# Another order of the 64 places in an expert's block of tokens

## The chip, the cores and the metric

The kernel runs on one core of a Trainium2 chip, the other cores idle. The metric is the device time of one execution in microseconds (us), the median over several executions. Sixteen DMA engines serve the core; "SP" is the queue that issues plain transfers, "POOL" the engine that issues the indirect ones (a list of row numbers instead of an address).

## The reference

The reference is a network of two layers. Each layer is a mixer (not touched here) and a mixture of experts over 64 experts, of which every token takes 8:

```python
scores = jax.nn.sigmoid(tf @ router_w)
_, idx = lax.top_k(scores + router_bias, TOP_K)          # TOP_K = 8, N_EXPERTS = 64
gate = jnp.take_along_axis(scores, idx, axis=1)
gate = ROUTED_SCALE * gate / jnp.sum(gate, -1, keepdims=True)
...
hb = jax.nn.silu(xb @ w1[e]) * (xb @ w3[e])              # for the tokens xb of expert e
acc = acc.at[tok].add((hb @ w2[e]) * g[:, None])
...
return acc[:n_tok] + shared                              # shared: the same form, for every token
```

Layer 0 has 512 tokens (4096 choices), layer 1 has 256 (2048 choices). All is float32; a token has 1024 values, an expert 256 hidden ones and 3 MB of weights.

How many tokens each expert gets follows from the inputs. Counted by running the reference's router on its own inputs, in the order of the experts 0 to 63:

- layer 0: 60 84 39 13 68 38 78 23 57 85 33 48 74 23 9 81 18 124 49 37 42 44 43 42 72 36 23 176 6 139 76 55 28 168 131 63 35 239 142 19 15 34 50 70 94 79 104 96 71 95 99 37 32 81 59 44 38 54 68 24 83 21 96 32
- layer 1: 65 42 3 38 140 5 29 6 60 19 3 10 30 26 103 55 8 68 13 42 42 15 15 10 54 75 28 24 11 18 27 3 35 18 29 72 7 42 4 19 31 20 27 3 41 5 1 33 27 40 29 43 25 8 26 24 3 67 68 24 33 38 62 57

## The kernel before

An expert's tokens are cut into blocks of 64 places. An expert with n tokens has ceil(n / 64) blocks: full ones, and a last one with what remains. That makes 98 blocks in layer 0 and 73 in layer 1; the loops run over multiples of four, 100 and 76, and the last blocks are empty.

`routing_stage` works out, for each of a token's eight choices, its block and its number in the block (0, 1, 2, ... in the order of the tokens). It then inverts that into lists. For each tile of 128 tokens (four in layer 0, two in layer 1), line L1502 on the vector engine writes a table `in_slot` of 64 columns for each choice that is 1 in the column of the choice's number; POOL multiplies it by the choice's row number (L1575); the vector engine writes the same kind of table over the blocks (L1505); TensorE multiplies the two (L1556). The result says which row sits in which place of which block; it is spread over 128 partitions by a small matmul with `g.spread` (L1561) and turned into two lists: `r["gather"]` and `r["scatter"]` (L1523 to L1527). A place without a token gets a row number beyond the last row, and the indirect transfer skips it.

`blocks_stage` then runs the blocks, one after another in the order of the experts. For each block:

- POOL issues two indirect gathers (L1644). A token's row of 4 KB is cut into four quarters of 1 KB. Gather u, for u = 0 and 1, fills 128 partitions: partition 32q + s holds quarter q of place 32u + s.
- The vector engine transposes what came (L1793), TensorE multiplies with the first two weights (L1717), ScalarE and the vector engine do the activation, TensorE turns the hidden values (L1710) and multiplies with the last weights (L1728).
- POOL issues one indirect scatter (L1660). Partition 64h + p sends half h, 2 KB, of the result of place p to its own row in memory.

Gathers are issued four blocks ahead of the block that TensorE works on, and scatters go three blocks behind it.

The weights of the experts come by SP (L212), one load of 3 MB per expert, into a ring of six slots; the load of expert e + 6 is issued when the last block of expert e is done. A load adds 1 to a semaphore on each DMA engine that ends its share, and TensorE goes on to an expert only when all sixteen have (`expert`, L1743: `pe.wait_ge(loaded[s], 16 * (turns + 1))`). The first instruction of TensorE behind that wait is the turning of the block before, at L1710, so a wait for weights stands in the trace in front of an L1710.

After both stages `expert_residual_stage` reads the scattered rows back and sums them.

Of the kernel before, what the change touches and what calls it, by code (L numbers as in the profile page):

```python
# [15 lines left out]
P = 128  # L16
# [12 lines left out]
TOPK = 8  # L29
# [7 lines left out]
SB = P // 2  # L37
# [29 lines left out]
ALU = mybir.AluOpType  # L67
# [1346 lines left out]
def routing_stage(g, l, tiles, r):  # L1414


    nc = g.nc
# [10 lines left out]
    with ExitStack() as ctx:  # L1428
# [9 lines left out]
        chosen_f, lin, blk, slot, val = (sb(n, [P, nt, TOPK]) for n in ("chosen_f", "lin", "blk", "slot", "val"))  # L1438
        free = r["w"][:, SLOTS - 2]
        if tiles[0] == 0:  # L1440
            ends = list(itertools.accumulate((nt * TOPK * EXPERTS, 2 * TOPK * SB, 2 * TOPK * NB, TOPK * EXPERTS)))
            onehot, in_slot, in_block = (free[:, a:b].rearrange("p (a b c) -> p a b c", a=n, b=TOPK)
                                         for a, b, n in zip([0] + ends, ends[:3], (nt, 2, 2)))
            small = free[:, ends[2]:]
        else:
            onehot, in_slot = (g.h[:, i].rearrange("p (a b c) -> p a b c", a=2, b=TOPK) for i in range(2))
# [5 lines left out]
        with nc.Block() as block:  # L1452
# [7 lines left out]
            def _(dve):  # L1460
                link = Chain(dve, step)
# [37 lines left out]
                for n in range(nt):  # L1499
                    if n >= 2:  # L1500
                        dve.wait_ge(indexed, n - 1)
                    link(nc.vector.tensor_tensor(in_slot[:, n % 2], g.iota[:, 0:SB].unsqueeze(1).broadcast_to([P, TOPK, SB]),  # L1502
                                                 slot[:, n].unsqueeze(2).broadcast_to([P, TOPK, SB]), ALU.is_equal))
                    marks["slot", n] = link.n
                    link(nc.vector.tensor_tensor(in_block[:, n % 2], g.iota[:, 0:NB].unsqueeze(1).broadcast_to([P, TOPK, NB]),  # L1505
                                                 blk[:, n].unsqueeze(2).broadcast_to([P, TOPK, NB]), ALU.is_equal))
                    marks["block", n] = link.n
# [939 lines left out]
```

## Time and profile before

| what | us |
|---|---|
| median of the runs shown (lowest, highest) | 2288.52 (2287.85, 2296.91) |
| the profiled execution's own time | 2285.25 |
| its span, first to last instruction | 2283.4 |
| blocks of layer 0, in the span | about 637 to 1235 |
| blocks of layer 1, in the span | about 1682 to 2225 |

The profile counts time from the start of the span. DMA share is the mean busy share of the sixteen DMA engines, worked out from the durations of their packets; packets overlap a little, so it can read 1.02. It is a mean, and does not tell one engine from another. A row of the timeline ends with the idle time of the engine before the instruction and with what ended it.

### The profile page before, as it was taken

The numbers are of one execution on the slowest core, as the hardware profiler recorded it, in microseconds if no ns is written. First come the engines' busy times: TensorE is split into PE (matmuls) and PEld (weight loads), VectorE is DVE, ScalarE is ACT, GpSimd is POOL, SyncE is SP. The second block draws the span as 40 slices with busy tenths as digits, with TensorE's granted clock in tenths as the row PEclk, the third lists the DMA queues.
The fourth block names the chain that finished last, engine by engine and source line by source line (L and its number), as shares of the span: only waits on it lengthen the run. The fifth ranks groups of instructions, "written<-read, shape, count | busy, mean of one in ns | idle before, by whom it ended". The sixth has DMA issues, their size and how long they took to land. (4 is left out here: it accounts for less than half of the span.)

```text
span 2283.4 us, 31808 instructions
## 1 busy us (share of the span) xinstructions
PE 1906.7 (84%) x10720; PEld 980.5 (43%) x10721; DVE 854.3 (37%) x1780; ACT 271.2 (12%) x549; POOL 654.7 (29%) x947
## 2 busy tenths in 40 slices
PE   6999994487689979999996788596689878877894
PEld 2334442354545534555553343244455444433442
DVE  0224446855623322333331827443343222222224
ACT  2122223212100000000001110101100000000001
POOL 0000000000256645666662000000056444444440
PEclk9999997799799999999998989798789999998997
DMA  8565410050379999989992670314369999999934
GB/s 349 219 235 208 186 37 1 1 212 28 157 273 410 411 415 411 388 344 412 387 412 114 255 276 30 147 37 161 134 261 409 412 414 413 412 413 410 408 138 202
DMA packets 99830, 601.66 MB, mean 263 GB/s; under 512 B 23232, under 2 KB 23339, under 8 KB 40300
## 3 DMA queue, kind: packets, MB, share of 16 engines
q1 hardware_dynamic: 64540, 499.67, 54.0%
q0 software_dynamic: 35216, 100.98, 11.8%
q8 instruction: 50, 0.82, 0.1%
q14 instruction: 24, 0.20, 0.0%
HBM read 590.50 MB, written 51.92 MB: 281 GB/s over the span
## 5 line engine op out<-in xcount | busy, mean ns | idle before, releaser
L1717 PE MATMUL bank<-moe_w,blk_xT 128*64 128x256 f32 x5632 | 682.0, 397 | 0.0
L1717 PEld LDWEIGHTS bank<-moe_w,blk_xT 128*64 128x64 f32 x5632 | 405.6, 142 | 219.2 <-issue 32.4
L1728 PE MATMUL bank<-moe_w,xt 128*64 128x512 f32 x1408 | 332.1, 592 | 1.5 <-DVE xt L1805 1.5
L1644 POOL DMA_INDIRECT ada_rows<-v_tokens,blk_gidx x264 | 272.5, 1032 | 140.4 <-issue 135.0
L1793 DVE STREAM_TRANSPOSE blk_xT<-ada_rows 128x512 f32<-128x512 f32 x132 | 94.0, 712 | 451.4 <-PE bank L1717 431.1
L492 PE MATMUL bank<-moe_w,xt 128*128 128x512 f32 x544 | 243.6, 605 | 12.7 <-DMA moe_w<-in_odd_w_in 9.9
L1660 POOL DMA_INDIRECT y_rows<-xt,blk_sidx x176 | 180.0, 1023 | 96.8 <-issue 48.4
L1812 DVE COPY xt<-bank 128x512 f32<-128x512 f32 x176 | 121.8, 692 | 149.3 <-PE bank L1728 149.3
L1776 ACT ACTIVATE xt<-bank 128x128 f32<-128x128 f32 x174 | 48.3, 278 | 1057.6 <-PE bank L1717 1057.6
L492 PEld LDWEIGHTS bank<-moe_w,xt 128*128 128x128 f32 x544 | 103.2, 193 | 147.0 <-issue 135.9
L1728 PEld LDWEIGHTS bank<-moe_w,xt 128*64 128x64 f32 x1408 | 100.9, 137 | 127.5 <-issue 100.5
L1710 PE MATMUL bank<-base,xt 128*128 128x128 f32 x176 | 58.2, 331 | 99.2 <-DMA moe_w<-in_experts 97.0
L1710 PEld LDWEIGHTS bank<-base,xt 128*128 128x128 f32 x176 | 24.4, 139 | 244.3 <-issue 138.9
L488 PE MATMUL bank<-xt,moe_w 128*128 128x512 f32 x256 | 113.1, 596 | 3.2 <-PEq L373 3.2
L1637 POOL COPY blk_gidx<-moe_gather 128x2 uint32 (+1 forms) x176 | 31.7, 182 | 253.7 <-DVE blk_xT L1793 252.0
L1644 POOL DMA_INDIRECT blk_came<-v_tokens,blk_gidx x88 | 90.6, 1030 | 43.6 <-issue 43.3
L1196 PE MATMUL bank<-moe_w 128*128 128x512 f32 x192 | 90.8, 632 | 14.4 <-DMA router_w<-in_router_w 14.4
L1793 DVE STREAM_TRANSPOSE blk_xT<-blk_came 128x512 f32<-128x512 f32 x44 | 31.3, 712 | 140.2 <-PE bank L1717 140.2
L1575 POOL TENSOR_TENSOR moe_w<-moe_w,router_val 128x512 f32<-128x512 f32 x4 | 8.3, 2080 | 254.8 <-DVE moe_w L1502 254.8
L1805 DVE COPY xt<-bank 128x128 f32<-128x128 f32 x174 | 49.4, 284 | 78.1 <-PE bank L1710 78.1
L488 PEld LDWEIGHTS bank<-xt,moe_w 128*128 128x128 f32 x256 | 47.6, 190 | 65.1 <-issue 60.7
L247 POOL DMA_DIRECT2D moe_w<-in_ada_w x20 | 10.8, 540 | 222.2 <-PE bank L260 222.2
(373 smaller groups left out, 1635.3 us busy)
## 6 DMA issues: line engine op xcount, KB each, us to landing
moe_w<-in_experts SPq DMA_DIRECT2D x128, 3072.0 KB, 34.2
moe_w<-in_ada_w POOLq DMA_DIRECT2D x20, 2048.0 KB, 8.3
moe_w<-y_rows SPq DMA_DIRECT2D x24, 1024.0 KB, 19.7
moe_w<-in_even_w_in SPq DMA_DIRECT2D x8, 2048.0 KB, 8.9
moe_w<-in_odd_w_in SPq DMA_DIRECT2D x7, 2048.0 KB, 12.3
moe_w<-in_ada_w SPq DMA_DIRECT2D x4, 2048.0 KB, 14.3
ada_rows<-v_tokens,blk_gidx POOLq DMA_INDIRECT x264
moe_w<-in_even_w_out SPq DMA_DIRECT2D x1, 4096.0 KB, 14.0
```

The lines of the kernel that those rows point to most:

```text
L488: last = nc.tensor.matmul(g.bank[n % BANKS][:, 0:b - a], w[:, k, j * P:(j + 1) * P], g.xt[:, k, a:b], start=k == 0, stop=k == KT - 1)
L492: last = nc.tensor.matmul(g.bank[n % BANKS][:], g.xt[:, k, i * P:(i + 1) * P], w[:, k, :], start=k == 0, stop=k == KT - 1)
L1196: last = nc.tensor.matmul(g.bank[u % 4][:], g.mix[:, k, i * P:(i + 1) * P], w[:, k, half * 512:(half + 1) * 512], start=k == 0, stop=k == ...
L1644: pool.indirect_dma_start(came[q][:, u], None, v_quarters, bass.IndirectOffsetOnAxis(ap=gidx[q][:, u:u + 1], axis=0), bounds_check=4 * n_t ...
L1660: pool.indirect_dma_start(y_halves, bass.IndirectOffsetOnAxis(ap=sidx[q][:], axis=0), y[:, q], None, bounds_check=2 * TOPK * n_tok - 1, oo ...
L1710: nc.tensor.transpose(g.bank[2][:, 0:P], hidden, g.ident).then_inc(hid_turned, 1)
L1717: last = nc.tensor.matmul(g.bank[1][64 * h:64 * h + 64, 0:HID], xT[:, k], w[:, s, (2 * k + h) * HID:(2 * k + h + 1) * HID], start=k == 0, ...
L1728: last = nc.tensor.matmul(g.bank[3][64 * h:64 * h + 64, :], hT[:, 64 * m:64 * m + 64], w[:, s, at:at + 512], start=m == 0, stop=m == 1)
L1776: nc.scalar.activation(silu, g.bank[1][:, 0:P], ACT.Silu).then_inc(silu_done, 1)
L1793: nc.vector.transpose(xT[:].rearrange("p k (u t) -> p u k t", u=2), came[q].rearrange("p u (k t) -> p u k t", k=KT)).then_inc(xt_ready, 1)
L1805: nc.vector.tensor_copy(hT, g.bank[2][:, 0:P]).then_inc(hid_ready, 1)
L1812: nc.vector.tensor_copy(y[:, q], g.bank[3][:]).then_inc(y_ready, 1)
```

## The change

Line L1502 becomes two instructions. Number n in a block no longer goes to place n. With n = 32 b + 4 c + r (b = 0, 1; c = 0 to 7; r = 0 to 3) it goes to place 8 c + 4 b + r. So numbers 0 to 31 take the places 0-3, 8-11, 16-19, ..., 56-59, and numbers 32 to 63 take the places 4-7, 12-15, ..., 60-63. Both lists, gather and scatter, are made from the same table and move together; a result still goes to the row of its token and choice.

```diff
-                    link(nc.vector.tensor_tensor(in_slot[:, n % 2], g.iota[:, 0:SB].unsqueeze(1).broadcast_to([P, TOPK, SB]),
-                                                 slot[:, n].unsqueeze(2).broadcast_to([P, TOPK, SB]), ALU.is_equal))
+                    for half in range(2):
+                        places = in_slot[:, n % 2].rearrange("p k (c b r) -> p k b c r", b=2, r=4)[:, :, half]
+                        numbers = g.iota[:, half * SB // 2:(half + 1) * SB // 2].rearrange("p (c r) -> p c r", r=4)
+                        link(nc.vector.tensor_tensor(places, numbers.unsqueeze(1).broadcast_to([P, TOPK, 8, 4]),
+                                                     slot[:, n].unsqueeze(2).unsqueeze(3).broadcast_to([P, TOPK, 8, 4]), ALU.is_equal))
                     marks["slot", n] = link.n
```

`link` makes each instruction of the vector engine wait for the one before it. Nothing in `blocks_stage` changes: the same transfers with the same count of rows, skipped and moved.

## Rows read from the trace of the kernel before

**Rows 1.** The page: DMA share in 40 slices, packets by size, POOL's queue.
```profile
DMA  8565410050379999989992670314369999999934
DMA packets 99830, 601.66 MB, mean 263 GB/s; under 512 B 23232, under 2 KB 23339, under 8 KB 40300
q0 software_dynamic: 35216, 100.98, 11.8%
```
**Rows 2.** Windows of 40 us, two in layer 0, then three in layer 1.
```profile
core 0: us, PE busy (x) PEld busy (x) DVE busy (x) ACT busy (x) POOL busy (x), PEclk, DMA share, GB/s
800.00:840.00 40.00, 28.41 (x177) 14.57 (x177) 8.46 (x18) 1.11 (x4) 15.69 (x22) 0.87 1.02 416
1000.00:1040.00 40.00, 40.00 (x296) 21.11 (x296) 13.13 (x30) 1.94 (x7) 24.71 (x36) 1.00 0.87 339
...
1720.00:1760.00 40.00, 40.00 (x294) 20.66 (x292) 12.54 (x29) 1.94 (x7) 24.34 (x37) 1.00 1.02 409
1880.00:1920.00 40.00, 34.29 (x242) 17.77 (x240) 10.63 (x24) 1.39 (x5) 20.74 (x30) 0.96 1.02 414
...
2120.00:2160.00 40.00, 30.52 (x199) 15.53 (x197) 9.25 (x20) 1.39 (x5) 15.76 (x24) 0.91 1.02 410
```
**Rows 3.** Waits in 640:1240 (layer 0): total us, times, longest us.
```profile
PE bank L1710 <- DMA moe_w<-in_experts: 16.6, 7, 3.9
```
**Rows 4.** Waits in 1680:2235 (layer 1), same columns.
```profile
PE bank L1710 <- DMA moe_w<-in_experts: 80.4, 39, 3.5
```
**Rows 5.** TensorE's timeline: start, us, instruction, idle before; the last waits for weights.
```profile
866.10 0.32 PE L1710 MATMUL bank<-base,xt 128*128 128x128 f32 x1 [3.64 <-DMA moe_w<-in_experts]
...
1212.06 0.33 PE L1710 MATMUL bank<-base,xt 128*128 128x128 f32 x1
...
1778.90 0.33 PE L1710 MATMUL bank<-base,xt 128*128 128x128 f32 x1 [2.43 <-DMA moe_w<-in_experts]
...
2202.01 0.32 PE L1710 MATMUL bank<-base,xt 128*128 128x128 f32 x1 [2.48 <-DMA moe_w<-in_experts]
```
**Rows 6.** Instructions by line in 640:1240, then in 1660:2240: the scatters' counts.
```profile
L1660 POOL DMA_INDIRECT y_rows<-xt,blk_sidx x100 | 102.3, 1023 | 49.3 <-issue 27.7 <-DVE xt L1812 19.2 <-POOL blk_sidx L1653 1.8
...
L1660 POOL DMA_INDIRECT y_rows<-xt,blk_sidx x76 | 77.6, 1022 | 47.5 <-DVE xt L1812 25.6 <-issue 20.7 <-POOL blk_sidx L1653 0.9
```
**Rows 7.** Scatters (L1660) by stretch, their issue times and us to landing: 1820:1826, 1854:1872, 2025:2054.
```profile
L1660 POOL DMA_INDIRECT y_rows<-xt,blk_sidx x1: 1026/1026/1026, 1823.6 to 1823.6; - x1
DMA to landing us min/median/max: 7.0/7.0/7.0
...
L1660 POOL DMA_INDIRECT y_rows<-xt,blk_sidx x2: 1026/1026/1026, 1857.4 to 1867.7; - x2
DMA to landing us min/median/max: 6.9/6.9/6.9
...
L1660 POOL DMA_INDIRECT y_rows<-xt,blk_sidx x4: 1021/1024/1026, 2028.3 to 2051.4; - x4
DMA to landing us min/median/max: 6.6/6.7/6.7
```
**Rows 8.** Loads (L212): issue of the last in layer 0; all loads' us to landing.
```profile
L212 SPq DMA_DIRECT2D moe_w<-in_experts x1: 368/368/368, 1173.2 to 1173.2; - x1
...
moe_w<-in_experts SPq DMA_DIRECT2D x128, 3072.0 KB, 34.2
```
**Rows 9.** Timeline of the routing of layer 0: the vector engine around L1502.
```profile
601.26 0.42 DVE L1488 TENSOR_TENSOR moe_w<-bank,moe_w 128x256 f32<-128x256 f32 x1
...
608.38 0.69 DVE L1502 TENSOR_TENSOR moe_w<-base,router_slot 128x512 f32<-128x512 f32 x1
...
616.44 0.69 DVE L1502 TENSOR_TENSOR moe_w<-base,router_slot 128x512 f32<-128x512 f32 x1 [3.41 <-PE bank L1556]
```

## What the change was predicted to do

> **What bounds the kernel now.** I read the page first, for where the DMA engines are full: the blocks of both layers [rows 1]. Then the windows: from about 690 to 960 and from 1720 to 2160 the share reads 1.02 at 409 to 416 GB/s, while in layer 1 TensorE idles up to a quarter of the time [rows 2]. Then who ends those idle times: in layer 1 TensorE waits for an expert's weights 39 times, 80.4 us in all [rows 4]; in layer 0 only 7 times, 16.6 us [rows 3]. Last the timeline, for where the last such wait stands. In layer 1 it is the last expert: 2202.01, in front of expert 63 [rows 5], so a later landing of that load ends the layer later, one for one. In layer 0 it is expert 27, at 866.10 [rows 5]; from there TensorE is the bound, and weights arrive before they are needed. So layer 1 is set by transfers, layer 0 by transfers up to expert 27.
>
> The loads themselves are not changed. What the change moves is which of the sixteen engines carries which gathered and scattered rows. A load counts as landed when all sixteen engines are through with their share of it, so the engine with the most rows of tokens sets when TensorE may go on. The question is which engine gets which partition.
>
> **Which engine carries which place.** No view names the engine, so I take it from the scatters. Each engine has eight of the 128 partitions, so eight places of one half. Three arrangements are near: eight neighbours (0-7); every eighth; or four neighbours and the four that lie 32 further on (0-3 and 32-35). With neighbours, a block of 8 tokens already fills an engine, and a scatter's landing would not depend on the tokens beyond that. With every eighth it would creep up by one row for every eight tokens. With four and four, the fullest engine sends four rows for 4 to 32 tokens and eight from 36 on: one step, at 32. The scatters at 2028.3 to 2051.4 belong to experts 39 to 42 of layer 1 (19, 31, 20, 27 tokens) and those whose landing the profile tells took 6.6 to 6.7 us; those at 1857.4 and 1867.7 to experts 19 and 20 (42 each), 6.9 us; the one at 1823.6 to expert 15 (55), 7.0 us [rows 7]. Flat from 19 to 31, then 0.2 to 0.3 us up. Four more rows of 2 KB are 8 KB, 0.29 us by the price below. I take four and four.
>
> The Trainium skill has the same in "DMA: Bandwidth & Descriptors", section The descriptor swizzle: the engine is 8 times partition/64, plus partition/4 modulo 8. That speaks against this change: four places and the four 32 further on share an engine, and the change puts numbers 0-3 and 16-19 on exactly such places. In the Trainium skill, the same page's section Specifications gives eight partitions per engine as a convention, and its section Why a DMA increments its semaphore by 16 and not by 1 says that some copies issued by POOL go in equal shares of the partitions, eight each for 128; by that the change would spread the rows and gain some 18 us, which is the second case below. The step at 32 tokens agrees with the first and not with the second.
>
> **What the change does to the fullest engine.** With four and four, a token costs 4 KB on each of two engines (two quarters in the gather, one half in the scatter): call that a unit. Before, the fullest engine carries numbers 0-3 and 32-35 of each block; after, numbers 0-3 and 16-19, since 16-19 go to places 32-35. A block with n tokens therefore adds min(4, max(0, n - 16)) - min(4, max(0, n - 32)) units: four for 20 to 32 tokens, none up to 16 or from 36. Over the token counts of the experts this is 81 units in layer 1 (16 blocks with four, the rest from 18, 19, 33 and 35 tokens) and 73 in layer 0. In layer 1 the fullest engine goes from 381 units to 462, the mean stays at 256. The block counts behind this, 73 and 98, fit the 76 and 100 that ran [rows 6].
>
> **The price of a unit.** Upper: 410 GB/s at a share of 1.02 [rows 2] is 25.1 GB/s for a busy engine, 0.163 us for 4 KB. From the rhythm of layer 1: experts 13 to 63 begin at 1778.90 and 2202.01 [rows 5], 8.46 us a load; a load is 192 KB or 48 units an engine, and the fullest engine carries 294 units of tokens in that stretch, 5.9 a load; 8.46 / 53.9 = 0.157 us. A place without a token is not free either: POOL's queue was busy 11.8% of sixteen engines' span, 4311 us; its 100.98 MB at 25.1 GB/s take 4023 us; the other 288 us over 23232 small packets [rows 1] are 0.012 us each. A unit more is a skip less, so 0.145 us net; ends 0.14 and 0.163.
>
> **Layer 1.** All 81 units fall in blocks from the tenth on (expert 6), whose gathers go out about when the engines are full at 1720 [rows 2]; the fullest engine has no idle time from then to expert 63. 81 x 0.145 = +11.7 us (11.3 to 13.2), at the last landing and so at the end of the layer.
>
> **Layer 0.** Up to the load of expert 27, gathers stand at block 38 and scatters at block 31: 24 units, less 3 from before the engines were full, 21. 21 x 0.145 = +3.0 us at 866.10. TensorE carries that to the end. Behind it, 49 units more meet weights that arrive early: the engines idle at 1000 to 1040 (share 0.87) [rows 2], and the last load goes out at 1173.2 and is needed at 1212.06, 38.9 us later, where a load lands in 34.2 us [rows 5, 8]. The margin is some 4.7 us; the units after that idle stretch, 29, cost 4.2 us. I take them as hidden. If that cover is gone, up to +4 us.
>
> **Routing.** L1502 on 512 columns takes 0.69 us; the nearest half-size instruction is 0.42 us [rows 9]. Two halves and the step between are 0.87, so +0.18 a tile. In layer 0 the first two tiles are hidden: the vector engine then waits 3.41 us for TensorE [rows 9]. Two tiles count in each layer: 4 x 0.18 = +0.7 us. The writes are runs of four with gaps; the rows show no such write. If it were free, the two would cost 0; if it doubled the instructions' time, 4 x 1.05 = +4 us. I take 0.7, by the row of the same size. POOL waits for the second of the two, TensorE for POOL; SP's and POOL's orders do not change, and no wait is added.
>
> **Sum.** 11.7 + 3.0 + 0.7 = +15.4 us. On the profiled execution (2285.25) that gives 2300.7; the median of the runs is 3.3 us above that execution, so 2304 for a median.
>
> **The rivals.**
>
> 1. *The engine with the most rows does not set the pace.* The loads run up to five ahead, the lightly loaded engines idle more, and if what bounds is the total of 410 GB/s rather than an engine, the fullest speeds up as the others fall quiet. For it: share and GB/s are flat through both layers [rows 2]. Against: with the mean engine's 256 / 64 = 4.0 units a load at 0.157 us, a load would take 52 x 0.157 = 8.2 us, and the rhythm is 8.46; and the wait asks for all sixteen. It decides if the fullest engine's price falls to about 0.13 us a unit, weights included. It gives the routing alone, +0.7: 2289, not slower.
> 2. *Eight neighbours on an engine.* Then the fullest one carries in layer 1 437 units before and 345 after, and up to expert 27 in layer 0 271 and 231: -13.3 and -5.8 us, both within the waits that exist [rows 3, 4]. With the routing -18.4: 2270, faster. Against: the step at 32 tokens [rows 7]; for it, only that a step of 0.2 to 0.3 us rests on a handful of scatters.
> 3. *The cover at the end of layer 0 is gone too*, and the strided write is dear: +4 and +2, 2310.
>
> **How the numbers follow.** The forecast holds with 0.68, rival 1 with 0.16, rival 2 with 0.08, rival 3 with 0.08. About 0.5% (11.4 us) is what a measurement of this kernel can tell from no change; that is 2277 to 2300. The forecast's own range is 2298 to 2309 by the ends of the prices; a tenth of it lies under 2300. Slower: 0.61 + 0.08 = 0.69. Same: 0.16 + 0.07 = 0.23. Faster: 0.08. For 8 in 10 the range takes in rival 1 and most of rival 3: 2289 to 2310.
>
> **What would show it.** In layer 1 the waits at L1710 for weights grow from 80.4 by about 12 us, and the steps between one-block experts from 8.46 to about 8.7; in layer 0 the waits up to expert 27 grow by 3. The scatters of blocks with 19 to 31 tokens land as late as the full ones do now, 6.9 to 7.0 us. The DMA share falls below 1.02 late in layer 1, with half of the engines ahead and idle. If the waits shrink, the arrangement is another one; if they stay while scatters land later, rival 1 is right. Two instructions at L1502 of far over 0.42 us would make the routing the wrong step.

## The result, and the profile after

The changed kernel takes 2313.66 us (median of 4 runs, 2313.01 to 2317.62), the kernel before 2288.18 in the same series (4 runs, 2284.40 to 2296.91): a ratio of 1.011 with a 95% interval of 1.0079 to 1.014, so 25.5 us slower. Forecast were 2304 us and a range of 2289 to 2310: the right sign and, as the runs below show, the right mechanism, but the time lies 3.7 us above the range. A single run of either kernel can lie several us from its median: the kernel before ran from 2281.48 to 2299.91 us over all series of this document. The profiled execution took 2313.03 us; its span is 2311.2, against 2283.4.

The page after, DMA share in 40 slices. It differs from [rows 1] in a few digits and moves the same bytes:

```profile
DMA  8565500050369999989992661304469999999934
DMA packets 99831, 601.66 MB, mean 260 GB/s; under 512 B 23233, under 2 KB 23340, under 8 KB 40301
```

So no work was added to the transfers. Next the windows of the blocks, the lines that answer to [rows 2]; the first here is a stretch of layer 0, the others lie in layer 1 (columns as there):

```profile
690.00:960.00 270.00, 250.60 (x1789) 130.55 (x1787) 77.51 (x173) 12.19 (x44) 150.08 (x217) 0.97 1.00 404
...
1735.00:1775.00 40.00, 40.00 (x294) 20.89 (x294) 12.84 (x29) 1.94 (x7) 24.13 (x36) 1.00 1.02 408
1895.00:1935.00 40.00, 33.29 (x218) 16.56 (x216) 10.68 (x24) 1.66 (x6) 19.07 (x29) 0.91 1.02 412
2055.00:2095.00 40.00, 29.84 (x187) 15.52 (x189) 7.77 (x17) 1.11 (x4) 15.79 (x22) 0.87 0.99 388
2135.00:2175.00 40.00, 30.78 (x198) 15.97 (x196) 7.57 (x18) 1.22 (x5) 14.04 (x21) 0.87 0.99 388
```

In layer 1, share and GB/s up to 1935 are those of before. From about 2055 the share is 0.99 at 388 GB/s, where before it was 1.02 at 410. In layer 0, from 690 to 960, it is 1.00 at 404 (before 1.02 at 411).

A mean share does not tell one engine from another, but the kept traces hold something that no view prints: the sixteen marks that each load sets on its semaphore, one by each engine that is through with its share. For the loads of layer 1 from the thirteenth on, the medians are these. In the kernel before, the first mark comes 19.6 us before the last, the eighth 13.5 and the ninth 11.3 us. In the changed kernel the first comes 24.5 us before the last, the eighth 22.7, the ninth only 14.1. So half of the engines run ahead of the other half, as the arrangement of the prediction has it: after the change eight engines carry 311 to 462 units of tokens and eight carry 94 to 157, two engines with each count. The early half sets its marks 12.1 to 13.8 us after the load was issued, where the last mark comes after 36.4 us. The marks do not name the engines.

The waits that answer to [rows 3] and [rows 4], layer 0 and then layer 1 of the changed kernel:

```profile
PE bank L1713 <- DMA moe_w<-in_experts: 20.5, 9, 3.8
...
PE bank L1713 <- DMA moe_w<-in_experts: 91.1, 42, 4.2
```

16.6 became 20.5, and 80.4 became 91.1. (Lines behind the change stand three further on: L1710 is now L1713.) The scatters that answer to [rows 7], first those of experts 19 and 20 (42 tokens each), then those of experts 39 to 42 (19, 31, 20 and 27 tokens):

```profile
L1663 POOL DMA_INDIRECT y_rows<-xt,blk_sidx x2: 1022/1022/1023, 1875.7 to 1882.7; - x2
DMA to landing us min/median/max: 7.1/7.1/7.1
...
L1663 POOL DMA_INDIRECT y_rows<-xt,blk_sidx x4: 1017/1022/1022, 2049.9 to 2073.7; - x4
DMA to landing us min/median/max: 7.2/7.2/7.2
```

Before, 19 to 31 tokens landed in 6.6 to 6.7 us and 42 in 6.9. These rows rest on few scatters: before, the trace tells the landing of two of the four and of one of the two, after, of one each (27 and 42 tokens). Over all of layer 1 it tells five with 24 to 29 tokens in this profile, 6.8 to 8.3 us with a median of 7.2, and in the changed kernel's second profile six with 19 to 31, 6.8 to 7.6 with a median of 7.2; in the kernel before, thirteen with 18 to 31 tokens took 6.2 to 6.9 with a median of 6.7. The step at 32 tokens is gone: the short blocks now take about as long as the long ones.

Where did the 27.8 us of span go? TensorE's timeline gives the ends of the stages. The first and the last L1713 of each layer's blocks, with expert 27 of layer 0 and experts 13 and 63 of layer 1 (1795.17 and 2231.23) between them:

```profile
665.97 0.33 PE L1713 MATMUL bank<-base,xt 128*128 128x128 f32 x1 [0.99 <-DVE xt L1834]
880.37 0.47 PE L1713 MATMUL bank<-base,xt 128*128 128x128 f32 x1 [3.69 <-DMA moe_w<-in_experts]
1219.07 0.32 PE L1713 MATMUL bank<-base,xt 128*128 128x128 f32 x1 [1.31 <-DMA moe_w<-in_experts]
1246.96 0.33 PE L1713 MATMUL bank<-base,xt 128*128 128x128 f32 x1
1707.40 0.33 PE L1713 MATMUL bank<-base,xt 128*128 128x128 f32 x1 [0.99 <-DVE xt L1834]
1795.17 0.47 PE L1713 MATMUL bank<-base,xt 128*128 128x128 f32 x1 [4.00 <-DMA moe_w<-in_experts]
2231.23 0.32 PE L1713 MATMUL bank<-base,xt 128*128 128x128 f32 x1 [0.95 <-DMA moe_w<-in_experts]
2253.54 0.33 PE L1713 MATMUL bank<-base,xt 128*128 128x128 f32 x1
```

And the same four ends in the kernel before:

```profile
654.87 0.33 PE L1710 MATMUL bank<-base,xt 128*128 128x128 f32 x1 [0.99 <-DVE xt L1831]
1228.80 0.33 PE L1710 MATMUL bank<-base,xt 128*128 128x128 f32 x1
1692.70 0.33 PE L1710 MATMUL bank<-base,xt 128*128 128x128 f32 x1 [0.99 <-DVE xt L1831]
2226.01 0.33 PE L1710 MATMUL bank<-base,xt 128*128 128x128 f32 x1
```

Blocks of layer 0: 573.9 us before, 581.0 after (+7.1). Blocks of layer 1: 533.3 and 546.1 (+12.8). That is +19.9 us in the blocks. The other +7.9 us lie outside them: the first block begins 11.1 us later, the stretch between the layers is 3.5 us shorter, the end 0.3 us longer. Ahead of the first block only the routing differs between the kernels. So one question was added to that of the mechanism: does the change cost those 7.9 us, or do they come and go without it?

### The profile page after: what moved, and what is told of

It is laid out like the page before. It is cut to its first block and busy times, and to the rows that moved or that the text cites. A ratio compares the mean times of both kernels' runs of the same rounds, so it can differ in the third digit from the quotient of the medians.

```text
span 2311.2 us, 31814 instructions
## 1 busy us (share of the span) xinstructions
PE 1919.3 (83%) x10720; PEld 988.3 (43%) x10721; DVE 856.0 (37%) x1786; ACT 271.2 (12%) x549; POOL 652.6 (28%) x947
## 3 DMA queue, kind: packets, MB, share of 16 engines
q0 software_dynamic: 35216, 100.98, 11.7%
## 5 line engine op out<-in xcount | busy, mean ns | idle before, releaser
L1713 PE MATMUL bank<-base,xt 128*128 128x128 f32 x176 | 59.4, 337 | 113.8 <-DMA moe_w<-in_experts 111.6
L1713 PEld LDWEIGHTS bank<-base,xt 128*128 128x128 f32 x176 | 24.8, 141 | 259.2 <-issue 157.9
```

The lines of the kernel that those rows point to most:

```text
L1713: nc.tensor.transpose(g.bank[2][:, 0:P], hidden, g.ident).then_inc(hid_turned, 1)
```

## The experiments

The theories. The forecast's: an engine serves four neighbouring places and the four 32 further on, and the engine with the most token rows sets when a load lands; then only the count on the fullest engine matters, in whatever way the places are dealt out. Against it: that the cost comes from the routing (the two strided writes), that it comes from something else in the arrangement than the count on the fullest engine, and that the total of the transfers sets the pace, so that places don't matter. Units are those of the prediction, 4 KB of token rows on the fullest engine, over layer 1: 381 before, 462 after.

**The two instructions alone.** Two half-size writes as in the changed kernel, but number n stays in place n (against the changed kernel's line):

```diff
-                        places = in_slot[:, n % 2].rearrange("p k (c b r) -> p k b c r", b=2, r=4)[:, :, half]
+                        places = in_slot[:, n % 2].rearrange("p k (b c r) -> p k b c r", b=2, r=4)[:, :, half]
```

> The table is written by two instructions of half the size, as in the changed kernel, but number n stays at place n. Theory A (the changed kernel is slower because its places load some DMA engines more): only the routing's +0.7 us is left, about 2289. Theory B (the changed kernel's extra time comes from the routing's instructions, or from the program's form, and shows ahead of the first block): the 10 to 11 us that its profile shows ahead of layer 0's first block come here too, about 2299.

Measured: 2288.48 us (12 runs) against 2288.60 (23 runs) of the kernel before, ratio 1.0008 (0.9989 to 1.0027). The blocks take 575.9 and 532.0 us. The routing is not where the time is. In the changed kernel's timeline the two halves, in a row whose time is for both:

```profile
618.67 0.88 DVE L1505 TENSOR_TENSOR moe_w<-base,router_slot 128x256 f32<-128x256 f32 x2
627.08 0.89 DVE L1505 TENSOR_TENSOR moe_w<-base,router_slot 128x256 f32<-128x256 f32 x2 [3.37 <-PE bank L1559]
```

0.88 us instead of 0.69 [rows 9]; here the new places with their gaps are written. The run above, whose halves have no gaps, has 0.88 and 0.89 in the same rows, so the gaps cost nothing.

**The new places in layer 1 alone.** Layer 0 (its first tile is tile 0) keeps the one instruction, layer 1 has the changed two:

```diff
+                    if tiles[0] == 0:
+                        link(nc.vector.tensor_tensor(in_slot[:, n % 2], g.iota[:, 0:SB].unsqueeze(1).broadcast_to([P, TOPK, SB]),
+                                                     slot[:, n].unsqueeze(2).broadcast_to([P, TOPK, SB]), ALU.is_equal))
+                    else:
+                        for half in range(2):
...
```

> The new places in layer 1 alone; layer 0 as before. Theory A: layer 1 pays what it paid in the changed kernel, 12 to 15 us, and layer 0 nothing, so 2300 to 2303. Theory B (the difference sits ahead of the blocks): layer 1 adds little, and with the changed routing of one layer alone the time is below 2295.

Measured: 2301.48 us (10 runs) against 2288.60, ratio 1.0053 (1.003 to 1.0076): +12.9 us. The blocks of layer 0 take 573.9 us as before, those of layer 1 546.0 as in the changed kernel. The cost of layer 1 stands by itself.

**A fuller engine.** Number n = 8c + 4b + r goes to place 32b + 4c + r, so that numbers 0 to 7 share an engine by the forecast's arrangement; the fullest engine then carries 519 units (against the lines of the changed kernel):

```diff
-                        places = in_slot[:, n % 2].rearrange("p k (c b r) -> p k b c r", b=2, r=4)[:, :, half]
-                        numbers = g.iota[:, half * SB // 2:(half + 1) * SB // 2].rearrange("p (c r) -> p c r", r=4)
+                        places = in_slot[:, n % 2].rearrange("p k (b c r) -> p k b c r", b=2, r=4)[:, :, half]
+                        numbers = g.iota[:, 0:SB].rearrange("p (c b r) -> p b c r", b=2, r=4)[:, half]
```

> Number n = 8c + 4b + r goes to place 32b + 4c + r, so that numbers 0 to 7 of every block lie on four neighbours and on the four that lie 32 further. Theory A (an engine serves such eight places, the fullest engine sets the pace): the fullest engine carries 519 units of 4 KB in layer 1 instead of 381, +138, of which 133 count: +19 us at 0.145 us a unit, and +41 units or 6 us up to expert 27 of layer 0, so 2314, and 2320 at the dearer price of 0.18 us that the changed kernel's layer 1 gives. Theory C (an engine serves eight neighbours): 437 to 479 units and 271 to 288, 59 units in all, +9 us, 2298. Theory D (the total sets the pace): 2289.

Measured: 2321.52 us (6 runs) against 2288.60, ratio 1.0143 (1.0114 to 1.0172): +32.9 us, a little over what the forecast's theory gave, far from the others. Its waits in layer 1, and the windows late in that layer beside one of the changed kernel's stretches:

```profile
PE bank L1713 <- DMA moe_w<-in_experts: 98.8, 42, 4.1
...
1895.00:1935.00 40.00, 31.99 (x219) 16.61 (x217) 9.15 (x20) 1.39 (x5) 18.68 (x27) 0.91 1.00 403
2135.00:2175.00 40.00, 31.65 (x200) 15.86 (x196) 8.34 (x19) 1.39 (x5) 15.26 (x24) 0.87 0.97 378
```

The share is down to 0.97 at 378 GB/s. The marks of the loads agree: twelve of the sixteen now come 20.5 us or more before the last (medians, counted as above).

**A less full engine.** If the count on the fullest engine is the cause, dealing the places out more evenly over the blocks must make the kernel faster than before. Number n of block k goes to place (n + 4k) modulo 64; one group of four further on with each block. The fullest engine then carries 271 units, near the mean of 256 (adding MAGIC and taking it away again rounds to a whole number):

```diff
-                link(nc.vector.scalar_tensor_tensor(flat(slot), flat(blk), -float(SB), flat(lin), ALU.mult, ALU.add))
+                link(nc.vector.scalar_tensor_tensor(flat(chosen_f), flat(blk), 4.0 - SB, flat(lin), ALU.mult, ALU.add))
+                link(nc.vector.tensor_scalar(flat(slot), flat(chosen_f), 1.0 / SB, -HALF_DOWN, ALU.mult, ALU.add))
+                link(nc.vector.tensor_scalar(flat(slot), flat(slot), MAGIC, None, ALU.add))
+                link(nc.vector.tensor_scalar(flat(slot), flat(slot), -MAGIC, None, ALU.add))
+                link(nc.vector.scalar_tensor_tensor(flat(slot), flat(slot), -float(SB), flat(chosen_f), ALU.mult, ALU.add))
```

> One table instruction as before, but number n of block k goes to place (n + 4k) modulo 64, so that each block begins on another engine; four small instructions more in the routing (+0.9 us a layer). Theory A: the fullest engine falls from 381 units to 271 in layer 1 (from the tenth block on 329 to 233, -96) and by 36 up to expert 27 of layer 0: -14 and -5 us, with the routing -17, so 2271. Theory C (eight neighbours): 437 to 275 and 271 to 205 units, -23 and -9 us, at most what the waits give, about 2260. Theory D (the total sets the pace): +2, 2290.

Measured: 2274.29 us (8 runs) against 2288.60, ratio 0.9933 (0.991 to 0.9955): 14.3 us faster than the kernel before, although the routing has four instructions more. Its waits in layer 1 and its windows late in that layer:

```profile
PE bank L1714 <- DMA moe_w<-in_experts: 72.9, 39, 3.5
...
1880.00:1920.00 40.00, 35.79 (x242) 19.00 (x244) 9.66 (x22) 1.66 (x6) 18.34 (x27) 0.91 1.02 412
2120.00:2160.00 40.00, 34.12 (x238) 17.45 (x236) 10.92 (x24) 1.67 (x6) 19.19 (x29) 0.96 1.02 412
```

80.4 us of waits [rows 4] became 72.9, and in the stretch from 2120 TensorE is busy for 34.12 of 40 us where it was 30.52 [rows 2], at about the same GB/s (412 and 410; the windows hold somewhat different experts). The engines as a whole are no faster there; what changed is how far apart they end: the first mark of a load now comes 5.4 us before the last instead of 19.6.

**The new places in layer 0 alone** (the edit of layer 1 with the condition turned round), **the changed kernel again, and the kernel before again**, the last two without an edit, for the 7.9 us outside the blocks.

> The new places in layer 0 alone; layer 1 as before. Layer 1 alone measured +12.9 us. If the parts add up and the first measurement of the changed kernel (+25.5) is its level, layer 0 costs 12 us: 2300. If layer 0 costs what its stretch of the changed kernel's profile shows (7.1 us from the first block to the last, of which 3.2 up to expert 27 as forecast, 2.6 in the first block of expert 27, 1.3 at expert 62), it is 2295 to 2296, and the rest of the +25.5 is scatter from run to run. The forecast's own step said +3.4: 2292.

> The changed kernel once more, with more runs. If +25 is its level: 2313 again, and its profile again reaches layer 0's first block some 11 us later than the kernel before. If the blocks alone are slower (7.1 + 12.8 us in its profile): about 2308 to 2309, and the time ahead of the first block differs from the first profile's 666.0 by chance.

> The kernel before once more, for a second profile. Blocks of layer 0 take 573.9 us from the first to the last turning, those of layer 1 533.3, again to about 2 us; the time ahead of the first block was 654.9 and may lie anywhere from 654 to 666, as in the other profiles, whose code up to the routing is the same.

Measured: layer 0 alone 2293.67 us (median of 11 runs; a twelfth took 5006.11 us and is left out) against 2289.97 (17 runs), ratio 1.0012 (0.9995 to 1.003): +3.7 us, an interval that still holds no change. The changed kernel again 2309.96 us (6 runs, 2300.90 to 2313.40), ratio 1.0081 (1.0058 to 1.0103): +20.0 us. The kernel before 2287.65 in one run, with a span of 2285.8. The ends of the stages in the changed kernel's second profile, a run of 2300.90 us:

```profile
657.55 0.33 PE L1713 MATMUL bank<-base,xt 128*128 128x128 f32 x1 [0.99 <-DVE xt L1834]
872.01 0.32 PE L1713 MATMUL bank<-base,xt 128*128 128x128 f32 x1 [3.65 <-DMA moe_w<-in_experts]
1236.76 0.33 PE L1713 MATMUL bank<-base,xt 128*128 128x128 f32 x1
1695.31 0.33 PE L1713 MATMUL bank<-base,xt 128*128 128x128 f32 x1 [0.99 <-DVE xt L1834]
2218.99 0.33 PE L1713 MATMUL bank<-base,xt 128*128 128x128 f32 x1 [1.10 <-DMA moe_w<-in_experts]
2241.30 0.33 PE L1713 MATMUL bank<-base,xt 128*128 128x128 f32 x1
```

The blocks take 579.2 and 546.0 us, +18.0 together; the same code ahead of them ends at 657.55, not at 665.97. The time outside the blocks is 1173.9 us here, 1184.1 in the first profile: the cost in the blocks repeats, the 7.9 us do not. The ten runs of the changed kernel in both series have a mean of 2310.8 us, the 55 of the kernel before in all series 2290.3: +20.5 us, close to the blocks' 18.0 to 19.9.

**The changed places, turned as well.** Both edits together: the changed kernel's table, after the turning by 4k. The fullest engine carries 278 units.

> The changed kernel's places, two instructions and all, but each block begins four numbers further than the one before: number n of block k is first turned to (n + 4k) modulo 64 and then goes to the changed kernel's place for that. Theory A (only the count of rows on the fullest engine matters): the fullest engine carries 278 units in layer 1 (239 of them from the tenth block on, turned kernel 233, kernel before 329) and 158 up to expert 27 of layer 0 (turned kernel 153, before 189): as fast as the turned kernel, about 2275, some 14 us under the kernel before, though the changed kernel's groups of four, eight apart, are all there. Theory E (groups eight apart are dear in themselves, through the writes of the table, the memory's ports or the lists): about 2295, 20 us over the turned kernel.

Measured: 2269.97 us (6 runs, 2264.74 to 2276.94) against 2291.32 (11 runs), ratio 0.991 (0.9882 to 0.9938): 21 us faster than the kernel before, with the very groups that made it 20 to 25 us slower. Its whole stretch in layer 1 has a share of 1.02 again:

```profile
1735.00:2175.00 440.00, 372.21 (x2542) 192.26 (x2540) 113.18 (x248) 17.18 (x62) 213.16 (x310) 0.94 1.02 413
```

The changed kernel has in the same stretch 2374 instructions of TensorE instead of 2542, at 401 GB/s:

```profile
1735.00:2175.00 440.00, 357.02 (x2374) 183.29 (x2374) 105.50 (x231) 15.90 (x58) 199.31 (x288) 0.92 1.01 401
```

All profiles together, from the same four ends of the stages and the span of each (us; the last column is the difference of the medians, each against the kernel before in the same series):

| kernel | units, layer 1 | blocks, layer 0 | blocks, layer 1 | both, against before | outside the blocks | medians |
|---|---|---|---|---|---|---|
| before | 381 | 573.9 | 533.3 | | 1176.2 | |
| before again | 381 | 574.1 | 533.2 | +0.1 | 1178.5 | one run |
| two instructions alone | 381 | 575.9 | 532.0 | +0.7 | 1171.8 | -0.1 |
| changed | 462 | 581.0 | 546.1 | +19.9 | 1184.1 | +25.5 |
| changed again | 462 | 579.2 | 546.0 | +18.0 | 1173.9 | +20.0 |
| new places, layer 1 alone | 462 | 573.9 | 546.0 | +12.7 | 1180.1 | +12.9 |
| new places, layer 0 alone | 381 | 578.4 | 533.0 | +4.2 | 1178.8 | +3.7 |
| fuller engine | 519 | 585.9 | 557.7 | +36.4 | 1176.0 | +32.9 |
| turned | 271 | 573.0 | 519.5 | -14.7 | 1179.8 | -14.3 |
| changed and turned | 278 | 570.6 | 518.6 | -18.0 | 1185.4 | -21.4 |

In layer 1 the time of the blocks follows the units to about 1 us, whatever the places; the time outside the blocks lies between 1171.8 and 1185.4 in no order, and is longest where the kernel is fastest. The marks of the loads in layer 1 say the same (medians, us before the last mark):

| kernel | units, layer 1 | first mark | eighth mark |
|---|---|---|---|
| fuller engine | 519 | 25.8 | 25.0 |
| changed | 462 | 24.5 | 22.7 |
| before | 381 | 19.6 | 13.5 |
| changed and turned | 278 | 3.8 | 2.6 |
| turned | 271 | 5.4 | 2.2 |

## Why the prediction missed its range

**The arrangement (right).** Four neighbours and the four 32 further on: short blocks now land as late as long ones, the kernel made fuller by that arrangement is slower, the two made more even by it are faster. The sign of the first result alone did not decide: the prediction's third arrangement, every eighth place, would also have made the change a loss (287 to 400 units, counted by place modulo 8), but by it the fuller engine would carry only 303 and the turned kernel 269, little to either side of the kernel before. Measured are +32.9 and -14.3 us. In the Trainium skill, "DMA: Bandwidth & Descriptors", section The descriptor swizzle, has this arrangement, for one plain transfer of 128 partitions, and these indirect transfers agree with it. Rival 2 read the equal shares of the Trainium skill (the same page, section Why a DMA increments its semaphore by 16 and not by 1) as eight neighbouring partitions; the Trainium skill states them for some direct copies and does not say that the partitions are neighbours. By that reading the change would have been a gain; the 25.5 us of loss speak against it for these transfers.

**The fullest engine sets the pace (right).** Rival 1, the total, would have left the fuller engine and the turned kernel where they were; they moved by +32.9 and -14.3 us. Nor did the fullest engine speed up as the others fell quiet, as that rival has it: its price rose, as the next part shows.

**The price of a unit (somewhat low, and not a constant).** Layer 1 was to cost 11.7 us (11.3 to 13.2) and cost 12.7 to 12.8. But a part of the cost is masked: up to the start of expert 63 it is +14.5 (523.8 against 509.3 us), and 1.7 of it are given back in the last block, where TensorE had the higher clock. From the kernel before, last block, then from the changed one:

```profile
2202.00:2226.00 24.00, 23.99 (x164) 12.49 (x164) 5.90 (x14) 1.11 (x4) 3.84 (x8) 0.93 0.08 28
```

```profile
2231.00:2253.00 22.00, 21.77 (x162) 11.72 (x164) 5.91 (x15) 1.11 (x4) 4.72 (x8) 1.00 0.08 30
```

A clock of 1.00 is the level of 2.4 GHz throughout, 0.93 a mean with some time at 1.2 GHz; the idle time ahead of that block was 2.48 us before [rows 5] and 0.95 after. So 14.5 / 81 = 0.18 us a unit, not 0.145. Counted as the prediction does, from the tenth block on, the fuller engine gives 26.1 / 133 = 0.20 up to the same point, the turned kernel -12.1 / -96 = 0.13, changed and turned -13.0 / -90 = 0.14. The rhythm of expert 13 to 63 came out as said, 436.06 / 50 = 8.72 us a load against 8.46. Units are dearer the more of them lie on one engine; the price of 0.145 fits the even end alone. Why it rises was not tried. What goes with it is that the share falls from 1.02 to 0.99 and 0.97, and that the packets get slower on the mean: from expert 13 to the last load, an 8 KB packet of weights took 319.7 ns in the kernel before, 325.1 in the changed one, 328.0 with the fuller engine and 319.1 in the turned kernel, while the median fell from 314 to 311 and 309 in the two crowded ones. (These are packet times of the kept traces, which no view prints.) So some packets slow down as the engines grow uneven; which ones, and why, stays open.

**Layer 0 up to expert 27 (right).** Forecast +3.0. From the first block to that wait it took 211.2 us before, 214.4 and 214.5 after, 214.3 with layer 0 alone: +3.1 to +3.3.

**The rest of layer 0 (the cover was not there).** This is a step of the prediction that failed: 29 units behind expert 27 were set to nothing, by a margin of 4.7 us worked out at the last load, that of expert 63, with the landing time of a median load. The load before it is the tight one. In the kernel before, the load of expert 62 was issued at 1167.6, landed at 1196.6 after 29.0 us and was needed at 1200.90: 4.3 us to spare (7.1 at expert 63, from the same marks). In the changed kernel its landing took 34.4 us, 5.4 more, and the margin was gone: the row at 1219.07 is expert 62, which now waits 1.31 us, 1.7 in the second profile; before, TensorE did not wait there. From expert 28 to the end the blocks take 346.0 us before, 347.3 and 348.0 after, 347.3 with layer 0 alone and 351.5 with the fuller engine: +1.3 to +2.0 for a term that I had set to nothing. The remaining 2.6 us of the +7.1 of the first profile are no cost of the change. Around expert 27, the kernel before, the changed one and the changed one again:

```profile
866.00:883.00 17.00, 16.90 (x124) 8.92 (x124) 4.72 (x11) 0.83 (x3) 7.18 (x11) 1.00 1.01 414
```

```profile
880.00:900.00 20.00, 19.63 (x126) 10.13 (x128) 4.88 (x12) 0.83 (x3) 7.58 (x11) 0.86 1.01 410
```

```profile
872.00:889.00 17.00, 16.98 (x124) 8.91 (x124) 4.76 (x12) 0.83 (x3) 7.15 (x11) 1.00 1.02 415
```

The same kernel does that stretch at a clock of 0.86 once and of 1.00 once, behind idle times of 3.69 and 3.65 us. The turned kernel has the slower form too (19.3 us instead of 16.7).

**Routing (right in size, and without weight).** 0.88 us for two halves where 0.87 was forecast; in the time it does not stand out from the interval of the first experiment.

**The sum, and the steps that put the range wrong.** Three sizes were wrong, none of them the mechanism. Layer 1 was +12.7 to +12.8 us instead of +11.7, since a unit on a crowded engine cost 0.18 us instead of 0.145. The end of layer 0 was +1.3 to +2.0 instead of nothing. And the range had no term for the scatter of runs: the step from the profiled execution to a median was one number, +3.3, and the upper end of 2310 was taken from rival 3. (The narrower 2298 to 2309, said to follow from the ends of the prices, does not: these give 2303 to 2306.)

With the measured terms, 12.7 + 3.2 + 1.7 and the routing's 0.7, the sum is +18.3 instead of +15.4, and by the prediction's own step of +3.3 the time would be 2307: inside the range. The two single layers, +12.9 and +3.7, add up to 16.6. What is left up to 2313.66 lies outside the blocks, in code that the change, but for the routing, does not touch: the changed kernel's medians in two series are 3.7 us apart, and its runs go from 2300.90 to 2317.62. So the first series lies high by some 5 us of scatter, and a range that took in this width as well would have reached beyond 2313.66. The three runs known beforehand, 2287.85 to 2296.91, already had 9 us between them, and I used only their median.

## What to carry to other kernels

When many small row transfers share the DMA engines with large loads, count the rows on each engine, not their total; blocks that are part full all load the same engines if each starts at place 0. Turning the start by one group of four places from block to block costs a few vector instructions; here it gained 0.7% alone and 0.9% together with the changed places. And in a forecast, give the scatter of unchanged code its own width; a margin that covers a term has to be read at every load behind it, not at the last alone.

## What the runs showed that was not expected

Ahead of the first block the changed code is the same but for the routing, yet that block began between 654.87 and 666.65 us after the start over these ten profiles. One part of it shows in the mixer of layer 0, which no kernel here changes. The stretch 390 to 410, and 450 to 470, in the kernel before, in the changed kernel, and in the changed kernel again:

```profile
390.00:410.00 20.00, 16.96 (x256) 12.51 (x252) 18.73 (x72) 1.79 (x3) 0.00 (x0) 1.00 0.01 2
450.00:470.00 20.00, 18.92 (x281) 13.17 (x275) 17.60 (x63) 1.19 (x2) 0.00 (x0) 1.00 0.01 2
```

```profile
390.00:410.00 20.00, 17.11 (x188) 12.55 (x183) 14.81 (x57) 1.59 (x3) 0.00 (x0) 0.73 0.00 1
450.00:470.00 20.00, 16.96 (x218) 12.35 (x216) 16.50 (x63) 1.64 (x3) 0.00 (x0) 0.83 0.01 2
```

```profile
390.00:410.00 20.00, 16.95 (x250) 13.27 (x249) 17.28 (x67) 1.79 (x3) 0.00 (x0) 0.94 0.01 2
450.00:470.00 20.00, 18.03 (x271) 12.67 (x272) 18.69 (x71) 1.19 (x2) 0.00 (x0) 1.00 0.01 2
```

The granted clock (1.00 is 2.4 GHz, less is a mean with time at 1.2 GHz) was 0.73 in a stretch where it was 1.00 in the kernel before and 0.94 in the same kernel's second profile; TensorE was busy for about 17 us of the 20 in all three. In the 20 us at 0.73 it ran 188 matmul instructions, at 0.94 250. The same two stretches sort all ten profiles: in the five whose first block began by 657.6 the clock was 0.94 or more in both, in the five where it began at 661.6 or later it was between 0.66 and 0.83 in at least one. The changed kernel is among the first and among the second. What makes the clock differ between executions of the same kernel stays open, and with it the few us that a forecast of this kernel cannot promise.

The second surprise is that a unit's price is not one number: 0.13 to 0.14 us when the places are made more even, 0.18 to 0.20 when they are made less so, where the price at an engine's 25.1 GB/s is 0.163. The scatters show it too: those of 18 to 31 tokens land some 0.5 us later than before (medians 6.7 and 7.2) for four more rows of 2 KB on the fullest engine, where 25.1 GB/s would make it 0.3.
